# A decoder layer with expert rows: superchunks of 128, 128, 256, 256, 256 tokens instead of four of 256

## The edit

The superchunks get sizes of their own, in tiles of 128 tokens: 1, 1, 2, 2, 2. There are five fronts, so the weights are read five times. Each front has its own first step and its own number of steps; a place in the front is scaled by `SPAN[c] / 256`. All operations that covered 256 tokens cover `CHUNK[c] * 128`. The banks of TensorE's results are counted through tables (`MAIN_AT`, `TURN_AT`), since a front of 128 tokens has fewer of some of them. The share of the v rows that TensorE sums has values for each front. The pooling makes only the window sums that a group needs, where before it made all four and weighed them with coefficients of 0.

```diff
-NC = SEQ // T
+CHUNK = (1, 1, 2, 2, 2)
+NC = len(CHUNK)
+TILES = SEQ // P
+FIRST = [sum(CHUNK[:c]) for c in range(NC + 1)]
...
-EARLY = 24
-STEPS = UNITS * TOPK
-PAIRS = NC * STEPS
 TILE = PH * TOPK
+PAIRS = TILES * TILE
+NOMINAL = 256
+SPAN = (146, 56, 200, 244, 256)
+BEGIN = (-122, 24, 80, 280, 524)
...
 def share_of_pe(p):
 
-    at, off = divmod(p - EARLY, STEPS)
-    if at == NC - 1:
+    if p >= BEGIN[-1] + SPAN[-1]:
         return 0.6
+    c = max(c for c in range(NC) if BEGIN[c] <= p)
+    off = (p - BEGIN[c]) * NOMINAL / SPAN[c]
     if off < ATC:
-        return 0.4 if off % PA >= 19 else 0.0
+        return SHARES[c][0] if off % PA >= 19 else 0.0
     if off < ATW:
         return 0.0
     if off < ATD:
-        return 0.4
-    return 0.75
+        return SHARES[c][1]
+    return SHARES[c][2] if off < ATD + 30 else SHARES[c][3]
+
+
+SHARES = ((0.0, 0.0, 0.0, 0.0), (0.4, 0.4, 0.75, 1.0), (0.4, 0.4, 0.75, 1.0), (0.4, 0.4, 0.75, 1.0), (0.4, 0.4, 0.75, 1.0))
...
         def step(c, off):
 
-            return EARLY + (c - 1) * STEPS + off
+            return BEGIN[c] + off * SPAN[c] // NOMINAL
...
-            def channels(dst_, w, src):
+            def channels(c, dst_, w, src):
 
+                tc = CHUNK[c] * P
                 for ct in range(2):
                     for k in range(KD):
-                        last = pe.matmul(dst_[:, ct * T:(ct + 1) * T], w[:, k, ct * P:(ct + 1) * P], src[:, k, :],
+                        last = pe.matmul(dst_[:, ct * tc:(ct + 1) * tc], w[:, k, ct * P:(ct + 1) * P], src[:, k, 0:tc],
                                          start=(k == 0), stop=(k == KD - 1))
                 return last
...
-                weave(o + PD, front_d(c, 0), 40)
-                weave(o + 2 * PD, front_d(c, 1), 40)
+                weave(o(PD), front_d(c, 0), 18 * CHUNK[c] + 4)
+                weave(o(2 * PD), front_d(c, 1), 18 * CHUNK[c] + 4)
```

More of the change, by code:

```diff
@@ L69, in step_of_v, with made_main, made_turn, ordinals @@
     return min(q + LEAD, PAIRED)
+DECAYS = (7, 8, 10, 11)
+CONV = (0, 1, 3, 4)
+def made_main(c, m):
+    if CHUNK[c] == NT:
+        return True
+    if m < AJ * MA:
+        return m % MA not in DECAYS[2:]
+    return not AJ * MA + MC + 2 <= m < AJ * MA + MC + 4
+def made_turn(c, m):
+    if m < AJ * TA:
+        return not (c == 0 and m % TA in CONV or CHUNK[c] < NT and m % TA in (6, 9))
+    return CHUNK[c] == NT or not AJ * TA + 2 <= m < AJ * TA + 4
+def ordinals(made, n):
+    table, total = [], 0
+    for c in range(NC):
+        table.append([])
+        for m in range(n):
+            table[c].append(total)
+            total += made(c, m)
+    return table + [[total]]
+MAIN_AT = ordinals(made_main, AJ * MA + MC + MW + MD)
+TURN_AT = ordinals(made_turn, AJ * TA + TW + TD)
+def where(q):
+    tile = q // TILE
+    c = max(c for c in range(NC) if FIRST[c] <= tile)
+    return c, tile - FIRST[c], q // TOPK - FIRST[c] * PH
 def share_of_pe(p):
-    at, off = divmod(p - EARLY, STEPS)
-    if at == NC - 1:
+    if p >= BEGIN[-1] + SPAN[-1]:
         return 0.6
+    c = max(c for c in range(NC) if BEGIN[c] <= p)
+    off = (p - BEGIN[c]) * NOMINAL / SPAN[c]
     if off < ATC:
-        return 0.4 if off % PA >= 19 else 0.0
+        return SHARES[c][0] if off % PA >= 19 else 0.0
     if off < ATW:
@@ L320, in step, with place @@
         def step(c, off):
-            return EARLY + (c - 1) * STEPS + off
+            return BEGIN[c] + off * SPAN[c] // NOMINAL
+        def place(c, x):
+            return lambda off: step(c, x + off)
         def row(table, q):
@@ L563, in front_a1 @@
             def front_a1(c, j, blocks):
-                o = step(c, j * PA)
+                o = place(c, j * PA)
+                tc = CHUNK[c] * P
                 for n in blocks:
-                    until(o + (0, 2, 4, 6, 9, 13, 16)[n])
+                    until(o((0, 2, 4, 6, 9, 13, 16)[n]))
                     w = block_in(c, j * (8 // RING), n)
                     dst_ = bank(c, j * MA, n)
-                    (tokens if n == 6 else channels)(dst_, w, xT).then_inc(block_done, 1)
+                    (tokens if n == 6 else channels)(c, dst_, w, xT).then_inc(block_done, 1)
                     if n >= 3 and c:
@@ L579, in front_a1 @@
                             for k in range(2):
-                                last = pe.matmul(dst_[:, ct * T:(ct + 1) * T], pw[:, k, ct * P:(ct + 1) * P],
-                                                 pooled[:, k, :], start=(k == 0), stop=(k == 1))
+                                last = pe.matmul(dst_[:, ct * tc:(ct + 1) * tc], pw[:, k, ct * P:(ct + 1) * P],
+                                                 pooled[:, k, 0:tc], start=(k == 0), stop=(k == 1))
                         last.then_inc(turn_ready, 1)
             def front_a2(c, j):
-                o = step(c, j * PA)
-                until(o + 19)
+                o = place(c, j * PA)
+                nt = CHUNK[c]
+                until(o(19))
                 if c:
@@ L591, in front_a2 @@
                     pe.wait_ge(conv_out, j * 4 + 2)
-                for t in range(NT):
+                for t in range(nt):
                     dst_ = turn_bank(c, j * TA, 5 + t)
@@ L617, in front_a2 @@
                 scan_scores(c, j, 0)
-                for s in range(4):
-                    if s < 3:
+                for s in range(2 * nt):
+                    if s < 2 * nt - 1:
                         scan_scores(c, j, s + 1)
-                    until(o + (22, 25, 28, 30)[s])
+                    until(o((22, 25, 28, 30)[s]))
                     scan_outputs(c, j, s)
@@ L639, in front_pair @@
             def front_pair(c, q):
-                o = step(c, ATC + q * PC)
-                until(o)
+                o = place(c, ATC + q * PC)
+                until(o(0))
                 w = block_in(c, BA // RING, 3 * q)
                 dst_ = bank(c, AJ * MA, 2 * q)
-                channels(dst_, w, xT).then_inc(block_done, 1)
+                channels(c, dst_, w, xT).then_inc(block_done, 1)
                 if q == 0:
@@ L678, in front_w @@
                 h = hb[c % 2]
-                for t in range(NT):
-                    until(o + 10 + 4 * t)
-                    pe.wait_ge(h_ready, c * NT + t + 1)
+                for t in range(CHUNK[c]):
+                    until(o(10 + 4 * t))
+                    pe.wait_ge(h_ready, FIRST[c] + t + 1)
                     for half in range(2):
@@ L704, in score @@
                     last.then_inc(turn_ready, 1)
-                o = step(c, ATD)
-                until(o)
+                o = place(c, ATD)
+                until(o(0))
                 unturned(pe, c, AJ * TA + TW)
                 query(0, 0)
-                until(o + 2)
+                until(o(2))
                 if c + 1 < NC:
@@ L881, in until @@
                             diagonal(o + 1 - LEAD2)
-                    for t in range(NC * NT):
+                    for t in range(TILES):
                         if o == step_of_v((t + 1) * TILE - 1) + 4:
@@ L906, in front_a1 @@
                     front_dt(0, 1)
-                until(o + 6)
+                until(o(6))
                 raw_conv(c, j, 0)
@@ L911, in front_a1 @@
                 conv_weights(c, j, 0)
-                until(o + 9)
+                until(o(9))
                 raw_conv(c, j, 1)
@@ L917, in silu_z @@
             def silu_z(c, j, g):
-                src = filled(c, j * 8 + 7 + g, 6 + 3 * g)[:, :].rearrange("p (t n) -> p t n", t=NT)
-                act.activation(zs[:, :, g * GW:(g + 1) * GW], src, ACT.Silu).then_inc(main_free, 1)
+                nt = CHUNK[c]
+                src = filled(c, j * 8 + 7 + g, j * MA + 6 + 3 * g)[:, 0:nt * GW].rearrange("p (t n) -> p t n", t=nt)
+                act.activation(zs[:, 0:nt, g * GW:(g + 1) * GW], src, ACT.Silu).then_inc(main_free, 1)
             def front_a2(c, j):
-                o = step(c, j * PA)
-                until(o + 12)
+                o = place(c, j * PA)
+                nt, tc = CHUNK[c], CHUNK[c] * P
+                until(o(12))
                 raw_conv(c, j, 2)
@@ L960, in front_a3 @@
             def front_a3(c, j):
-                o = step(c, j * PA)
-                for s in range(4):
-                    until(o + (20, 21, 23, 26)[s])
+                o = place(c, j * PA)
+                steps = 2 * CHUNK[c]
+                for s in range(steps):
+                    until(o((20, 21, 23, 26)[s]))
                     decays(c, j, s)
@@ L966, in front_a3 @@
                         silu_z(c, j, 1)
-                until(o + 30)
+                until(o(30))
                 act.wait_ge(rms_in, c * AJ + j + 1)
-                act.activation(rms[:, :], rms[:, :], ACT.Sqrt).then_inc(rms_sqrt, 1)
+                act.activation(rms[:, 0:steps], rms[:, 0:steps], ACT.Sqrt).then_inc(rms_sqrt, 1)
                 act.wait_ge(rms_rstd, c * AJ + j + 1)
-                for s in range(4):
+                for s in range(steps):
```

(77 more changed lines are left out.)

405 lines of the change are left out of this document (203 added, 202 removed).

## The program it belongs to

```python
proj = h @ w_in                      # pool values | z | x,B,C | dt | gates
a = pool_mixer(pool_in, ...)         # trailing means over 2, 4, 8, 16, minus self, a map per group
m = ssm_mixer(z, xbc, dt_raw, ...)   # conv of 4 taps, silu, scan in chunks of 128, gated RMS norm, out map
merged = sigmoid(g_pool) * a + sigmoid(g_ssm) * m
h = layer_norm(alpha * h + merged @ w_out)
...
q = (h @ w_q)                        # 8 heads x 2 halves of 128
s = einsum('thkc,knc->thkn', q, sub_keys)
top_s, top_i = top_k(s, 16)          # of 128 keys on each side
best_s, best_pos = top_k(all sums of the two sides, 16)
gate = softmax(best_s)
act = gelu(h . expert_u[idx]) * gate # 128 rows of u for each token
out = sum(act * expert_v[idx])       # 128 rows of v for each token
h = layer_norm(alpha * h + out)
```

## Where the time went without the edit

| what | value |
|---|---|
| time, median of 3 runs | 3959.09 us (3956.55 to 3968.5) |
| profiled execution: time, span | 3955.94 us, 3953.8 us |
| mean granted TensorE clock | 0.888 of full speed |
| busy: TensorE, VectorE, ScalarE, GpSimd | 79%, 77%, 23%, 53% |
| read from HBM, written | 1326.85 MB, 4.19 MB: 337 GB/s over the span |
| GpSimd's wait for the first indices | 540.7 us |

### Profiler output for the unedited kernel

How to read it: one execution, slowest core, us unless ns; L and a number is a source line. 1 busy time by engine, 2 the same in 40 slices (tenths; PEclk the granted TensorE clock), 3 DMA queues, 4 the chain that set the end, 5 groups by cost and what they waited for, 6 DMA issues and landing times.

```text
span 3953.8 us, 39965 instructions
## 1 busy us (share of the span) xinstructions
PE 3111.7 (79%) x12052; PEld 2232.6 (56%) x12052; DVE 3045.3 (77%) x8003; ACT 923.6 (23%) x2201; POOL 2109.0 (53%) x1839
## 2 busy tenths in 40 slices
PE   8999963899987778999888768997987776565665
PEld 7888852677776435777676435775775432121221
DVE  4443289888887899888876999887777898667667
ACT  3332102243412112334311112432411111011111
POOL 0000014667766667667665667665665667555553
PEclk9999986999998888999998888998998887776877
DMA  4233347999999999999999999998999999999997
GB/s 159 99 116 131 140 152 246 332 376 399 392 398 402 323 371 372 377 392 397 379 384 397 344 363 380 372 395 327 385 371 379 334 332 354 406 422 421 422 422 332
DMA packets 306565, 1333.72 MB, mean 337 GB/s; under 512 B 34352, under 2 KB 38832, under 8 KB 249008
## 3 DMA queue, kind: packets, MB, share of 16 engines
q0 software_dynamic: 262656, 1073.86, 70.6%
q1 hardware_dynamic: 42400, 252.61, 16.3%
q10 hardware_dynamic: 1296, 4.72, 0.3%
HBM read 1326.85 MB, written 4.19 MB: 337 GB/s over the span
## 4 chain that ended last, share of the span: by engine, by line
PE 35%; DVE 26%; DMA 17%; issue 9%; POOL 5%; DVEq 4%; ACT 3%; another core or an unknown queue 1%; ACTq 0%; SPq 0%; POOLq 0%
PE main L471 16%; DVE rowbuf L1401 7%; DMA rowbuf<-ev,idx 5%; DVE acc L1426 5%; DVE late L1368 4%; DMA rowbuf<-euv,idx 4%; PE main L479 4%; POOL rowbuf L432 3%; PE vbank L549 3%; PE turn L534 3%; PE main L669 3%; PE main L654 2%; DMA ring<-euv,idx 2%; DVEq L1314 2%; DMA xT<-euv,idx 2%
## 5 line engine op out<-in xcount | busy, mean ns | idle before, releaser
L432 POOL DMA_INDIRECT rowbuf<-eu,idx x800 | 908.4, 1135 | 1027.8 <-DVE idx L1382 540.7
L1401 DVE CUSTOM_DVE_ANT_0 rowbuf<-rowbuf,hb 128x1024 f32<-128x1024 f32 x884 | 1078.8, 1221 | 148.6 <-DMA rowbuf<-eu,idx 62.8
L432 POOL DMA_INDIRECT rowbuf<-ev,idx x800 | 913.5, 1142 | 497.9 <-PE vbank L549 240.9
L549 PE MATMUL vbank<-rowbuf,vdiag 128*128 128x512 f32 x1340 | 756.4, 708 | 352.4 <-ACT vdiag L851 224.8
L471 PE MATMUL main<-xT,ring 128*128 128x256 f32 x3584 | 798.7, 383 | 83.7 <-ACT mm L894 71.5
L471 PEld LDWEIGHTS main<-xT,ring 128*128 128x128 f32 x3584 | 689.9, 193 | 187.0 <-issue 91.7
L1426 DVE SCALAR_TENSOR_TENSOR acc<-rowbuf,hact,acc 128x1024 f32<-128x1024 f32 x549 | 705.8, 1286 | 115.0 <-DMA rowbuf<-ev,idx 90.1
L549 PEld LDWEIGHTS vbank<-rowbuf,vdiag 128*128 128x128 f32 x1340 | 283.9, 224 | 744.6 <-issue 433.1
L851 ACT ACTIVATE vdiag<-ident,hact 128x128 f32<-128x128 f32 x417 | 149.2, 393 | 477.3 <-DVE hact L1409 458.2
L654 PE MATMUL main<-late,ring 128*128 128x256 f32 x1024 | 231.9, 388 | 20.7 <-issue 15.3
L471 PE MATMUL main<-early,ring 128*128 128x256 f32 x1024 | 230.3, 384 | 0.7 <-ACT early L1014 0.7
(11 more groups left out here) (227 smaller groups left out, 3443.0 us busy)
## 6 DMA issues: line engine op xcount, KB each, us to landing
ring<-wblocks SPq DMA_DIRECT2D x224, 1024.0 KB
rowbuf<-eu,idx POOLq DMA_INDIRECT x800
rowbuf<-ev,idx POOLq DMA_INDIRECT x800
xT<-xt SPq DMA_DIRECT2D x4, 1024.0 KB, 16.9
pw<-poolw SPq DMA_DIRECT2D x16, 256.0 KB
zy<-x SPq DMA_DIRECT2D x4, 1024.0 KB
h_out<-acc ACTq DMA_DIRECT2D x8, 512.0 KB
craw_ln<-ln1g SPq DMA_DIRECT2D x4, 512.0 KB
```

Of the source, the lines that this page charges most:

```text
L432: pool.indirect_dma_start(rows[r], None, (eu, ev)[table], bass.IndirectOffsetOnAxis(ap=idx[c % 2][:, u, k:k + 1], axis=0)).then_inc(row_re ...
L549: last = pe.matmul(vbank[half][:, :], vdiag[:, n % DIAGS, :], r[:, half * 512:(half + 1) * 512], start=first, stop=False, skip_group_check ...
L1401: last = dve.tensor_tensor_reduce(r, r, hb[c % 2][:, t, :], 1.0, 0.0, ALU.mult, ALU.add, hdot[:, g % 2, k:k + 1])
```

## Measured

Change in run time: +1.2%.

The changed kernel takes 4008.61 us (median of 9 runs, 3989.85 to 4028.89) against 3959.44 us for the kernel before (10 runs): a ratio of 1.0122, 95% interval 1.0098 to 1.0146. It is slower by 1.2%. The profiled execution took 3996.57 us, with a span of 3994.7 us against 3953.8 us, so 41 us have to be found in these two traces (49 us lie between the medians).

What follows compares the result with a forecast made beforehand. The prediction took the DMA transfers to set the pace from about 890 us on and counted DMA time: -265 + 150 + 67 + 30 = -18 us, from 3959 to about 3940 us, range 3860 to 4020.

Steps and rivals of the forecast that it cites:

- The idle start: Start to step 24, DMA engines 37% busy in the first 593 us: step 24 moves from 640 to near 375 us, -265 us.
- The halving of a 128-token front: TensorE's blocks in 128-token fronts: a 256-column block takes 6.91 us, a 128-token block should halve; scan steps and top-k halve too.
- The fifth weight pass: Weight transfers of the added front: one more pass, +150 us of DMA time that can't be hidden later.
- The second front: 128-token front beside 56 pairs: 340 us chain, 370 us with row work; transfers fill 303 us, 67 us stay idle.
- The third front: Front with 200 steps instead of 256: denser on TensorE, another 30 us.
- VectorE's shorter pooling: Pooling on VectorE: off the path while the DMA engines are full, no term in the sum.
- The strongest way to a slower kernel: Second front's waits between engines don't halve: 450 us, 147 us idle instead of 67, about 4020 us; any slower kernel 0.34.
- From step 280 on: Stretch from step 280 to the end: no term in the sum, so no change.

## Afterwards

### Why the prediction was wrong

The forecast was 18 us faster, 3940 us; the kernel takes 4008.61 us, 1.2% slower (interval 1.0 to 1.5%). A step below is the place of one pair of rows in the order of the work: the first front ends at step 24, the second and third run from there to step 280. The main cause: the 128-token front that leaves the idle start goes into a stretch where the fronts, and no longer the transfers, set the pace, so nearly none of it is hidden. The start to step 24 fell from 661 to 375 us, and steps 24 to 280, which now hold 384 tokens of front instead of 256, rose from 875 to 1180 us.

Two runs show it. With half of the third front's weight matmuls left out, all transfers and all rows kept, that front fell from 807 to 719 us, where the DMA engines are 97% busy, and the kernel from a ratio of 1.0122 to 0.9933: there TensorE's matmuls set the pace. With 4 steps of pairs beside the second front instead of 56, that front still took 334 us of its 375 us (from the end of one choice of experts to the next), TensorE busy for 295 us of them: there the front's own work sets the pace. That the smaller superchunks, with their spans and shares, cost the time, and not the new pooling that came with them, is shown by the run with four superchunks and the rest kept: 0.998 (0.9949 to 1.0012).

By stages the forecast and the traces compare so. The sum put step 24 at 640 us before and 375 us after (265 us less), the second front at 370 us, and so the third at 875 + 150 + 67 + 30 - 370 = 752 us, with nothing changed behind step 280. Measured were 661 and 375 us (286 us less), 373 us, 807 us, and 22 us more behind step 280. The spans differ by +41 us instead of -18 us, and of these 59 us the third front has 55, the second 3 and the end 22, less 21 for the start.

The prediction counted time of the DMA engines: idle time that goes, transfers that come. With the measured shares this gives 180 us more packet time in the two queues together and 128 us less idle time (492 us to 364 us), so 52 us, beside the 41 us between the two spans; the shares are rounded. Such an account must close, since busy and idle time make up the span: it says where the time went and not why. Term by term (idle times are 1 minus the DMA share, times the stretch):

- *The idle start, -265 us.* Right in mechanism and a little small, since step 24 came at 661 us before and not at 640 us: up to step 24 the DMA engines' idle time fell from 399 us (0.63 of 595 us and 0.36 of 66 us) to 120 us (0.36 of 311 us and 0.13 of 64 us), 279 us less. After the change it came at 375 us, as estimated.
- *The halving of a 128-token front.* Right for a block (3.57 us against 6.91 us) and for the way to the first row (311 us against 595 us). The 24 pairs behind it took as long as before (64 against 66 us).
- *The fifth weight pass, +150 us that cannot be hidden later.* Measured 163 us of queue time. But it is not what the second front costs: with only an eighth of its weight bytes loaded, that front took 366 us instead of 373 us, and the kernel stayed at 1.0137 (1.0086 to 1.0188). The bytes are a true entry of the account, yet taking them away there makes idle DMA time, since that front doesn't wait for them.
- *The second front, 370 us with 67 us idle.* Right: 373 us, 0.17 of it idle, 63 us. The estimate of its own chain, 340 us, was right too: 334 us with next to no pairs beside it. With half of its matmuls left out it still took 345 us, with VectorE's row sums cut to an eighth 365 us.
- *The third front, "denser on TensorE: another 30 us".* This is the step that failed. The prediction let the transfers go on setting the pace, with 30 us on top; with half of its matmuls left out the front took 719 us, so TensorE's matmuls held it 88 us above that. Its DMA engines are idle 0.10 of 807 us, 81 us, where the stretch before had 26 us. A shorter span takes pairs out, but no front work, and few of TensorE's rows: 80 rows fall to TensorE in these 200 steps, 90 in the 256 steps before (320 and 360 matmul records, four for each row). So TensorE's busy time is 706 us against 721 us before. An estimate from that busy time points the same way: at the 82% of before 706 us take 860 us, and at 90% still 784 us, more than the 696 us of transfers in the prediction's own figures (150 + 200 x 2.73). The 99% of the DMA engines between 890 and 1484 us was read as the limit of the stage, but it is the limit at 256 pairs for each front; with 200 pairs the front is. With 252 pairs beside the same front it took 880 us, the DMA engines 96% busy.
- *VectorE's shorter pooling, held to be off the path.* That holds: nothing measurable with four superchunks.
- *The strongest way to a slower kernel: a second front of 450 us.* It did not happen; the loss was one front later. That 4008.61 us lies inside the stated range and near this rival's 4020 us is luck, since another front lost the time.
- *From step 280 on*, which the sum took as even, 22 us were lost: the last front ends 12 steps earlier, and 12 more pairs run at the end, 35 us there for 13 us saved under the fronts. No reason was given for putting this at nothing.

The sum with what was measured: 180 us more transfers, 279 us less idle at the start, 63 us idle in the second front, 55 us more idle in the third, 33 us more in the rest: +52 us, where the forecast had -18.

What stays open: how the second front's 334 us divide between TensorE and the way over ScalarE and VectorE: half of its matmuls, 97 us of TensorE's time by count and 69 us in the trace, gave back only 28 us. Open too is what the raised share of the v rows on TensorE (1.0 instead of 0.75 late in each front) costs: by the table it puts 80 rows there in the third front instead of 70, some 20 us of TensorE's time at the 161 us measured for 80, and no run has the old shares with the new superchunks. A run that gave most of TensorE's v rows in both fronts to VectorE doesn't answer it: it was slower still (1.0294, 1.0226 to 1.0363), and in the third front TensorE stood three times before a late row, up to 41.7 us.

### What to carry to other kernels

A resource that is 97 to 99% busy in a stage limits that stage only at its present mix of work; before work is moved into it or the mix is thinned, add up every engine's busy time at the new mix, and take the next limit from there. Idle time at the start is worth filling only if the work that leaves it lands where some engine has time for it: here 286 us left and 305 us came back, as the third front took 807 us where its transfers need 719 us. When pieces get smaller, ask what still runs beside what: no more pairs ran under the fronts than before (the last front ends at step 780 instead of 792), and only those are cheap (41 us for the pairs beside the second front, 35 us for 12 pairs at the end).

### What the hardware showed that was not expected

In the run in which VectorE's row work covered 128 of 1024 columns beside the second and third front, some blocks of the third front went through TensorE at about a tenth of their pace. One of them (TensorE's timeline: start us, us, what, idle before and what ended it):

```profile
1002.64 0.58 PE L525 MATMUL main<-xT,ring 128*128 128x256 f32 x1 [1.13 <-issue]
1004.73 0.59 PE L525 MATMUL main<-xT,ring 128*128 128x256 f32 x1 [1.51 <-issue]
1006.83 0.59 PE L525 MATMUL main<-xT,ring 128*128 128x256 f32 x1 [1.51 <-issue]
1008.93 0.58 PE L525 MATMUL main<-xT,ring 128*128 128x256 f32 x1 [1.52 <-issue]
1011.76 0.59 PE L525 MATMUL main<-xT,ring 128*128 128x256 f32 x1 [2.24 <-issue]
```

One record starts every 2.1 to 2.8 us instead of every 0.22 us, and no wait for a semaphore is seen. The stretch has these numbers:

```profile
1002.00:1026.00 24.00, 5.86 (x10) 2.94 (x11) 3.70 (x17) 0.00 (x0) 15.55 (x17) 0.51 1.03 409
```

All 16 DMA engines are full, 409 GB/s, and 9.81 of the 9.82 MB are gathers of rows; the pace is back when the burst ends (from 1030 to 1034 us the DMA share is 0.55, and 21 records go through). TensorE's granted clock is 0.51 there, about 1.2 GHz, the lower of its two levels, where it was 0.98 from 985 to 1000 us; half the clock can double a record's time and doesn't explain a tenfold one. In the run that took most of TensorE's rows away as well, TensorE made 13 records in 27 us (972 to 999 us) with the DMA engines as full (1.03, 411 GB/s). So far the two only come together: whether the instructions themselves came late behind the gathers was not tried. What is shown is that 294 us less work on VectorE made the third front 68 us longer.
